# Selected keys projected in the loop over landing token tiles, and the low squared rows ahead of the down splits in the first FFN chunk

### Which function is being tuned?

```python
def hybrid_mixer(u, w_in, pos_k, w1k, w2k, pos_v, w1v, w2v, sinks, w_branch_a, w_branch_b, w_out):
    q_a, kc, vc, ks, vs, kw, vw, g_a, q_b, k_b, v_b, gate_a, gate_b = jnp.split(u @ w_in, split_offsets(), axis=-1)
    ...
    y_a = o_a.reshape(B, S, NSA_Q) @ w_branch_a
    y_b = o_b.reshape(B, S, SWA_Q) @ w_branch_b
    merged = jax.nn.sigmoid(gate_a) * y_a + jax.nn.sigmoid(gate_b) * y_b
    return merged @ w_out

# layer, with x of 1024 tokens x 1024 channels, float32
h = layer_norm(alpha * x + hybrid_mixer(x, ...), ln1_g, ln1_b)
ff = jnp.square(jax.nn.relu(h @ w_up)) @ w_down          # 1024 -> 4096 -> 1024
h = layer_norm(alpha * h + ff, ln2_g, ln2_b)
```

### What does the change do?

The weights of compressed keys, compressed values and selected keys land together in five pieces of one, one, two, two and two token tiles, in places of their own (`f_raw`, `f_hi`, `f_lo`) instead of in the ring; the units `kv0` to `kv3` and `ks` are gone. The loop over landing token tiles makes three products in place of two, and all high-times-high ones first. The selected keys stay in their PSUM banks 5 and 6 until the window keys are projected, and all eight copies of them are then made. Other PSUM banks, and the order of some VectorE work ahead of the values, are moved to fit. The filler products after the first two parts are 4 and 2 in place of 6 and 6. In the first FFN chunk the high and low parts of the squared rows come ahead of the splits of `down1` on ScalarE and of `down0` and `down1` on VectorE.

```diff
@@ -83,9 +83,14 @@
 GELU_IN = (2.0 / np.pi) ** 0.5
 
 
-UNITS = ([(f"kv{i}", 2, 2 * P) for i in range(KT // 2)] + [("kb", KT, P)]
+
+
+FIRST_COLS = (COL_KC, COL_VC, COL_KS)
+FIRST = [(0, 1), (1, 2), (2, 4), (4, 6), (6, 8)]
+FIRST_OF = [i for i, (k0, k1) in enumerate(FIRST) for _ in range(k0, k1)]
+UNITS = ([("kb", KT, P)]
          + [(f"q{i}", KT // 2, HALF) for i in range(4)] + [(f"v{i}", KT // 2, VALUE_COLS) for i in range(2)]
-         + [(f"cmp_w1_{i}", CT // 2, CMP_HIDDEN) for i in range(4)] + [("kw", KT, P), ("ks", KT, P)]
+         + [(f"cmp_w1_{i}", CT // 2, CMP_HIDDEN) for i in range(4)] + [("kw", KT, P)]
          + [(f"gate{i}", KT // 2, HALF) for i in range(8)]
          + [(f"branch{i}", 2, D_MODEL) for i in range(4)] + [(f"out{i}", 2, D_MODEL) for i in range(4)]
          + [("up0", KT // 2, HALF), ("up1", KT // 2, HALF)]
@@ -93,7 +98,7 @@
             ([(f"up{2 * j + 2}", KT // 2, HALF), (f"up{2 * j + 3}", KT // 2, HALF)] if j + 1 < FC else [])
             + [(f"down{2 * j}", 2, D_MODEL), (f"down{2 * j + 1}", 2, D_MODEL)]])
 U = {name: n for n, (name, _, _) in enumerate(UNITS)}
-INPUT_READ = U["ks"]
+INPUT_READ = U["kw"]
 LATE = U["branch0"]
 
 
@@ -101,7 +106,7 @@
 LAST = len(UNITS) - 1
 QUERIES_AT = 194
 WINDOW_KEYS_AT, TURNS_AT = 147, 77
-RAW_RING = ([(3 + 8 * i, 0, LAST) for i in range(5)] + [(67, INPUT_READ + 6, LAST), (WINDOW_KEYS_AT, U["out0"], LAST)]
+RAW_RING = ([(3 + 8 * i, 0, LAST) for i in range(5)] + [(67, U["gate4"], LAST), (WINDOW_KEYS_AT, U["out0"], LAST)]
             + [(107, U["out1"], LAST), (115, U["out2"], LAST), (QUERIES_AT, U["out3"], LAST)]
             + [(TURNS_AT + 16 * i, U["up3"], LAST) for i in range(2)] + [(177, U["up3"], LAST)])
 HI_RING = ([(43 + 8 * i, 0, LAST, 0) for i in range(3)] + [(169 + 8 * i, 0, U["q3"], 0) for i in range(2)]
...
@@ -227,8 +232,8 @@
         if kind in ("scores", "maxima", "exp", "sums", "scale"):
             u, r = PARTS[n]
             first_slc = u["number"] == KV
-            return {"scores": {"maxima": n if n == KV * R else n - 1, "piece": HIDDEN_PIECES, "ks_low": 4 * KV if first_slc else 0,
-                               "kw_low": n > KV * R, "cmp_low": u["kind"] == "wc"},
+            return {"scores": {"maxima": n - 1, "piece": HIDDEN_PIECES, "ks_low": 4 * KV if first_slc else 0,
+                               "kw_low": n >= KV * R, "cmp_low": u["kind"] == "wc"},
                     "maxima": {"scores": n + 1, "turn": TURNED_BEFORE[u["number"]]},
                     "exp": {"maxima": n + 1, "exp_table": 1}, "sums": {"exp": n + 1}, "scale": {"sums": n + 1}}[kind]
         if kind in ("turn", "high", "low", "weigh"):
@@ -239,10 +244,9 @@
                     "weigh": {"low": n + 1, "ks_low": 4 * KV, "out": u["step"] if u["opens"] and i == 0 else 0}}[kind]
         gate = n - HIDDEN_PIECES
         return {"project_kw": lambda: {"piece": HIDDEN_PIECES, **split(U["kw"], 1)},
-                "project_ks": lambda: {"project_kw": 1, **split(U["ks"], 1)},
                 "out_part": lambda: {"weigh": STEP_END[n] + 1, "out": n}, "out": lambda: {"out_part": n + 1},
                 "o_high": lambda: {"out": n + 1}, "o_low": lambda: {"o_high": n + 1},
-                "ks_high": lambda: {"project_ks": n // (2 * KV) + 1},
+                "ks_high": lambda: {"project_kw": 1},
                 "ks_low": lambda: {"ks_high": 2 * KV * (n // (2 * KV) + 1)},
                 "kw_high": lambda: {"project_kw": 1}, "kw_low": lambda: {"kw_high": 1},
                 "hidden_out": lambda: {"piece": HIDDEN_PIECES}, "gelu_cube": lambda: {"hidden_out": 1},
@@ -250,7 +254,7 @@
                 "gelu_turn": lambda: {"gelu_end": 1}, "gelu_turned": lambda: {"gelu_turn": 1},
                 "compress": lambda: {"gelu_turned": 1}, "cmp_high": lambda: {"compress": 1},
                 "cmp_low": lambda: {"cmp_high": 1},
-                "piece": lambda: {"project_ks": 2 * (gate >= 0), **split(PIECE_UNITS[n // 4], n % 4 // 2),
+                "piece": lambda: {"project_kw": gate >= 0, **split(PIECE_UNITS[n // 4], n % 4 // 2),
                                   "hidden_out": gate >= 0, "gate_out": max(0, gate) // KT},
                 "exp_table": lambda: {"gelu_tanh": 1}, "sigmoid": lambda: {"exp": len(PARTS), "gate_out": 2 * (n + 1)},
                 "gate_out": lambda: {"piece": HIDDEN_PIECES + KT * (n + 1), "compress": 1},
...
@@ -325,6 +329,9 @@
     w_hi = [sb(f"w_hi{i}", at, [P, UNIT], F32R) for i, (at, _, _, _) in enumerate(HI_RING)]
 
 
+    f_raw = sb("f_raw", 194, [P, KT, len(FIRST_COLS) * P])
+    f_lo = sb("f_lo", 194, [P, KT, len(FIRST_COLS) * P], F32R)
+    f_hi = sb("f_hi", 147, [P, KT, len(FIRST_COLS) * P], F32R)
     x_raw = sb("x_raw", 67, [P, KT, SEQ])
...
@@ -396,13 +403,13 @@
 
         return ps[:, bank:bank + 2, :].rearrange("p a b -> p (a b)")
 
-    KC_BANK, VC_BANK, KB_BANK, Q_BANK, HIDDEN_BANK = 0, 2, 4, (5, 6), 7
-    QT_BANK = {"swa": 4, "nsa": 7}
-    GT_BANK, CMP_BANK, KW_BANK, KS_BANK = 4, 4, 2, 5
+    KC_BANK, VC_BANK, KB_BANK, Q_BANK, HIDDEN_BANK = 0, 2, 4, (7, 4), 7
+    QT_BANK = {"swa": 7, "nsa": 4}
+    GT_BANK, CMP_BANK, KW_BANK, KS_BANK = 4, 4, 0, 5
     IDLE_BANK = 7
 
     VT_BANK = 0
-    VALUES = [((3,), 5), ((4,), 6), ((0, 1, 2), 1), ((5,), 2), ((6,), 0), ((7,), 1)]
...
@@ -547,7 +557,7 @@
         return float(np.float32(-HEAD_DIM ** -0.5 / slope(mixer, head)))
 
     def score_row(number):
-        return wide(number % 2 if number < KV * R else 2 * (number % 2))
+        return wide(2 + number % 2 if number < KV * R else 2 * (number % 2))
...
@@ -627,8 +637,9 @@
 
 
         for part, (k, cols) in enumerate(X_PARTS):
-            if part == 0 or (k % 2 == 0 and k > 0):
-                load_unit(U["kv0"] + k // 2)
+            k0, k1 = FIRST[FIRST_OF[k]]
+            if k == k0 and cols.start == 0:
+                sp.dma_start(f_raw[:, k0:k1, :], first_weights[FIRST_OF[k]]).then_inc(f_loaded[FIRST_OF[k]], 16)
...
@@ -762,8 +773,10 @@
 
 
         for part, (k, cols) in enumerate(X_PARTS):
-            if part == 0 or (k % 2 == 0 and k > 0):
-                split(U["kv0"] + k // 2)
+            k0, k1 = FIRST[FIRST_OF[k]]
+            if k == k0 and cols.start == 0:
+                act.wait_ge(f_loaded[FIRST_OF[k]], 16)
+                act.activation(f_hi[:, k0:k1, :], f_raw[:, k0:k1, :], ACT.Copy).then_inc(f_hi_ready, 1)
             act.wait_ge(x_loaded[part], 16)
...
@@ -866,10 +879,8 @@
                 gate_out(n)
             elif kind == "ks_high":
                 half, copy = divmod(n, 2 * KV)
-                if half == 0:
-                    act.wait_ge(selected_half_done, 1)
-                else:
-                    act.wait_ge(unit_done, U["ks"] + 1)
+                act.wait_ge(unit_done, INPUT_READ + 1)
+                act.wait_ge(own_copied, 2)
                 keys_high("slc", KS_BANK + half, [copy], half)
             elif kind == "kw_high":
                 act.wait_ge(unit_done, U["kw"] + 1)
@@ -941,9 +952,12 @@
             square(j)
             if j > 0:
                 split(U[f"down{2 * j}"])
+            else:
+                hidden_high(j)
             if j < FC - 1:
                 split(U[f"down{2 * j + 1}"])
-            hidden_high(j)
+            if j > 0:
+                hidden_high(j)
             if j + 2 < FC:
                 split(U[f"up{2 * j + 4}"])
         split(U[f"down{2 * FC - 1}"])
@@ -1008,8 +1022,11 @@
 
         dve.memset(idle[:, :], 0.0).then_inc(idle_ready, 1)
         for part, (k, cols) in enumerate(X_PARTS):
-            if part == 0 or (k % 2 == 0 and k > 0):
-                split(U["kv0"] + k // 2)
+            k0, k1 = FIRST[FIRST_OF[k]]
+            if k == k0 and cols.start == 0:
+                dve.wait_ge(f_hi_ready, FIRST_OF[k] + 1)
+                dve.tensor_tensor(f_lo[:, k0:k1, :], f_raw[:, k0:k1, :], f_hi[:, k0:k1, :],
+                                  ALU.subtract).then_inc(f_lo_ready, 1)
             dve.wait_ge(xh_ready, part + 1)
...
@@ -1018,12 +1035,13 @@
         dve.tensor_scalar(sink_neg[:, :], sink_row[:, :], -1.0, None, ALU.mult).then_inc(sink_neg_ready, 1)
         dve.wait_ge(query_in, 16)
         dve.tensor_scalar(seen[:, :], query[:, :], float(CMP_LEN - 1), None, ALU.is_ge).then_inc(seen_ready, 1)
-        for name in ("q0", "q1", "q2", "q3"):
+        for name in ("q0", "q1", "q2"):
             split(U[name])
-        dve.wait_ge(unit_done, U["kb"])
+        dve.wait_ge(first_done, 1)
         blocks(0)
+        keys_low("swa", KB_BANK)
+        split(U["q3"])
         split(U["v0"])
-        keys_low("swa", KB_BANK)
         split(U["v1"])
         blocks(1)
         blocks_low(0)
@@ -1242,10 +1260,13 @@
         for j in range(FC):
             if j + 1 < FC:
                 split(U[f"up{2 * j + 3}"])
+            if j == 0:
+                hidden_low(j)
             split(U[f"down{2 * j}"])
             if j + 1 < FC:
                 split(U[f"down{2 * j + 1}"])
-            hidden_low(j)
+            if j > 0:
```

(97 more changed lines are left out.)

### What does the profiler show before the change?

The page is one execution under the profiler, slowest core; times in us unless marked ns, Lnnn a source line. Parts: engine busy times, 40 slices in busy tenths (PEclk is TensorE's granted clock), DMA queues, the critical chain, the costliest instruction groups (busy, mean ns, idle before and its releaser), DMA issues.

```text
span 306.9 us, 4130 instructions; the slowest of 8 cores (302.1 to 306.9 us)
## 1 busy us (share of the span) xinstructions
PE 290.3 (95%) x1466; PEld 237.3 (77%) x1466; DVE 250.5 (82%) x375; ACT 211.3 (69%) x329; POOL 45.3 (15%) x55
## 2 busy tenths in 40 slices
PE   8999996999999999999999999989799999999991
PEld 3588876999998887688878776657588888888880
DVE  2469779997986789999997995588979889889496
ACT  3475586466678598989799965319939779779430
POOL 4003000035011411883362000000000000000000
PEclk9999997999999999999999999999899999999998
DMA  7999698024693078403948999999999999996001
GB/s 156 295 332 337 252 296 294 0 68 140 247 294 144 0 218 304 167 0 140 265 147 230 303 345 334 347 333 349 332 348 317 303 345 345 342 325 240 0 2 68
DMA packets 14949, 71.37 MB, mean 233 GB/s; under 512 B 1424, under 2 KB 1696, under 8 KB 8528
## 3 DMA queue, kind: packets, MB, share of 16 engines
q1 hardware_dynamic: 14624, 70.36, 69.2%
q0 software_dynamic: 304, 0.74, 1.0%
HBM read 70.57 MB, written 0.52 MB: 232 GB/s over the span
## 4 chain that ended last, share of the span: by engine, by line
PE 69%; DVE 22%; DMA 5%; issue 2%; ACT 2%; POOL 1%; SPq 0%; DVEq 0%
PE ps L1270 44%; DVE w_lo L963 7%; PE ps L1318 7%; PE ps L1593 4%; PE ps L1471 3%; DVE cx_raw L999 3%; PE ps L1458 3%; PE ps L1443 2%; DMA w_raw<-w_q 2%; DMA x_raw<-x_t 2%; DVE pt_lo L1105 2%; DVE p_wc L1089 2%; DVE cx_lo L1005 1%; PE ps L1667 1%; DVE k_slc L971 1%
## 5 line engine op out<-in xcount | busy, mean ns | idle before, releaser
L963 DVE TENSOR_TENSOR w_lo<-w_raw,w_hi 128x1024 fp32r<-128x1024 f32 (+3 forms) x122 | 133.8, 1141 | 16.7 <-ACT w_hi L732 15.8
L732 ACT ACTIVATE w_hi<-w_raw 128x1024 fp32r<-128x1024 f32 (+3 forms) x122 | 113.2, 981 | 11.8 <-DMA w_raw<-w_q 7.3
L1270 PE MATMUL ps<-w_hi,u_hi 128*128 128x512 f32 (+1 forms) x68 | 26.3, 387 | 1.8 <-DVE u_lo L1239 1.8
L1270 PE MATMUL ps<-w_lo,u_hi 128*128 128x512 f32 (+1 forms) x68 | 26.3, 387 | 0.0
L1270 PE MATMUL ps<-w_hi,u_lo 128*128 128x512 f32 (+1 forms) x68 | 26.3, 387 | 0.0
L1105 DVE TENSOR_TENSOR pt_lo<-ps,pt_hi 128x512 fp32r<-128x512 f32 (+1 forms) x32 | 21.2, 684 | 2.8 <-ACT pt_hi L832 2.6
L1270 PE MATMUL ps<-w_hi,turned_hi 128*128 128x512 f32 x56 | 22.5, 402 | 0.0
L1270 PE MATMUL ps<-w_hi,turned_lo 128*128 128x512 f32 x56 | 21.9, 391 | 0.0
L1270 PE MATMUL ps<-w_lo,turned_hi 128*128 128x512 f32 x56 | 21.8, 390 | 0.0
L832 ACT ACTIVATE pt_hi<-ps 128x512 fp32r<-128x512 f32 (+1 forms) x32 | 18.1, 596 | 1.9 <-PE ps L1458 1.7
L1270 PE MATMUL ps<-w_hi,xh 128*128 128x256 f32 (+3 forms) x56 | 18.7, 334 | 0.1
(11 more groups left out here) (198 smaller groups left out, 657.5 us busy)
## 6 DMA issues: line engine op xcount, KB each, us to landing
w_raw<-w_up SPq DMA_DIRECT2D x16, 1024.0 KB, 18.0
w_raw<-w_down SPq DMA_DIRECT2D x16, 1024.0 KB, 19.4
w_raw<-w_gate SPq DMA_DIRECT2D x8, 1024.0 KB, 7.6
w_raw<-w_q SPq DMA_DIRECT2D x4, 1024.0 KB, 9.5
w_raw<-w_cmp_w SPq DMA_DIRECT2D x4, 1024.0 KB, 7.7
w_raw<-w_branch SPq DMA_DIRECT2D x4, 1024.0 KB, 6.9
w_raw<-w_out SPq DMA_DIRECT2D x4, 1024.0 KB, 14.2
x_raw<-x_t SPq DMA_DIRECT2D x7, 512.0 KB, 12.0
```

The lines of the kernel that those rows point to most:

```text
L732: act.activation(hi_of(n)[:, tiles], unit(w_raw, RAW_SLOT, n)[:, tiles], ACT.Copy).then_inc(w_hi_ready, 1)
L963: dve.tensor_tensor(lo_of(n)[:, tiles], unit(w_raw, RAW_SLOT, n)[:, tiles], hi_of(n)[:, tiles], ALU.subtract).then_inc(w_lo_ready, 1)
L1270: done = pe.matmul(to, stat, moving[columns], start=first and n == 0, stop=last and n == 2)
```

### How long did it take before?

| what | value |
|---|---|
| median of 3 runs | 308.59 us (308.42 to 309.58) |
| profiled execution | 308.71 us |
| its span, slowest core (of 302.1 to 306.9) | 306.9 us |
| TensorE busy | 290.3 us (95%) |
| VectorE busy | 250.5 us (82%) |
| ScalarE busy | 211.3 us (69%) |
| DMA over the span | 232 GB/s |
| shares of the chain that ended last | PE 69%, DVE 22%, DMA 5%, issue 2%, ACT 2% |

### What did the forecast say?

The prediction took TensorE to bound the kernel where the change acts, with VectorE becoming the limit in the attention part: 308.6 - 4.0 (attention part) - 1.7 (first FFN chunk) = 302.9 us, range 299.8 to 306.3.

### Faster or slower?

Run time went up by 2.3%.

The changed kernel takes 316.53 us against 309.58 us for the kernel before on the same chip, a ratio of 1.0227 (95% interval 1.0201 to 1.0253): slower by 2.3%, where 302.9 us was forecast. (In experiments 3 and 5 some cores ran much of most executions at a granted clock of about 0.8; there only the cores or executions at the usual clock are compared.)

What follows compares the result with a forecast made beforehand.

Steps and rivals of the forecast that it cites:

- TensorE reaches the attention part about 5.2 us later: End of value projections: loop ends about 10 us later, 4.8 us comes back before the values, leaving 5.2 us.
- What the larger early loads gave back: Loop over landing token tiles: slightly larger early loads give back 0.4 us of the 1.4 us gained by filling waits.
- The wait of 2.99 us ahead of the values: Before the values: TensorE's 2.99 us wait for low weights of the value projection comes back.
- the 1.8 us to get back: Stretch before the values: TensorE's clock of 0.93 there, worth about 1.8 us of 26.2, comes back.
- the 11.0 us of products taken out of the attention part are gained: Attention part: TensorE skips 11.0 us of selected-key products, about 5.8 us gained by its work alone, 4.0 us kept.
- The 2.64 and 3.35 us of VectorE's idle time: VectorE idle to 107 us and from 118 us; it can bring forward only some gate splits there.
- the way to the other side: Attention part: VectorE uses none of its idle time, part ends 5.2 us later, 312.1 us; slower by over 0.5%: 0.06.
- the low squared rows ahead of the down splits gain 1.7 us: First FFN chunk: with low squared rows ahead of down-weight splits, about 1.7 us of TensorE's wait goes.
- The wait of 1.78 us: First FFN chunk: TensorE waits 1.78 us for low squared rows, which VectorE writes after eight weight splits.

Runs made afterwards that it cites:

- experiments 3 and 5: 3: changed kernel, selected keys projected from first channel tile only, median 327.7 us; 5: changed kernel, two gate units' splits and pieces moved ahead, median 330.29 us.

### Why was the prediction wrong?

**Forecast: TensorE reaches the attention part about 5.2 us later.** Nearly right. The 48 products more in the loop are 10.9 us at 0.227 us each, and the loop ended 10.2 us later by the median of the cores, as forecast, and 12.0 us later on the slowest core, which also waited 2.7 us for its second half tile of tokens. What the larger early loads gave back (0.4 us in the forecast) no run shows by itself. The wait of 2.99 us ahead of the values went, and the clock of 0.93 there became 1.00. But that clock was the slowest core's: five of the eight cores had 1.00 from 40 to 90 us in the kernel before as well, and so had none of the 1.8 us to get back. The median core copied the hidden row of the compression at 90.0 us instead of 83.9, 6.1 us later.

**Forecast: the 11.0 us of products taken out of the attention part are gained, less what VectorE cannot keep up with, for a net gain of 4.0 us.** This is the step that failed. Nothing was gained. From the hidden row to the merge of the branches the kernel before takes 97.6 us and the changed one 98.2 us (medians of the cores). The kernel before with 42 of these 48 products simply left out takes 97.5 us there and 309.14 us in all, 1.0022 (1.0000 to 1.0044) times the time before. TensorE was busy 96.33 of 97.60 us in that part, yet it was not the limit where these products stood. When they went, idle time took most of their place, as waits for the low parts of the compressed values and selected keys and for the turned GELU row, and slower products took the rest. With the 42 products gone from the kernel before, TensorE was busy 5.49 of 11.00 us from 96 to 107 us and its granted clock was 0.69 there. In the changed kernel it was busy 5.48 of 11.00 us from 107 to 118 us, at 0.78. Of the 10.9 us taken out of the changed kernel's attention part, TensorE's busy time shows only 6.05 us as gone (core 2), since the products that stayed ran at a mean clock of 0.95 where it had been 1.00; its idle time rose by 7.25 us, and the part became 1.2 us longer. The forecast had neither the waits nor the clock. What a fuller TensorE there would give back was not tried.

VectorE has about 87.5 us of work in the part and ScalarE about 83 us, each engine in one fixed order with waits for the others, and this work stayed. The 2.64 and 3.35 us of VectorE's idle time were read as time that could be squeezed out. Over the whole part VectorE was idle for 10.1 us before, 9.7 us with the 42 products left out and 10.8 us in the changed kernel, so none of it was. Behind the first selected score row TensorE was busy nearly all the time again (69.66 of 72.70 us in the changed kernel, 63.37 of 64.40 before). Whether TensorE, VectorE or a link between the engines holds the length there was not isolated.

**The main cause of the slowdown** is therefore the later arrival at the attention part, 6.1 us of the 8.0 us that the end of the FFN came later, kept whole. The kernel before with nothing but 26 filler products ahead of the value groups, which made the hidden row 5.3 us later, took 313.16 us, and was 5.3 us later at the merge and at the end of the FFN as well. The changed kernel with its front put back (no selected-key products in the loop, the queries in their own banks, the last query split ahead of the compressed blocks), and with all else as changed, took 310.29 us, 1.0053 times the time before instead of 1.0227.

What of the 6.1 us belongs to the added products alone stays open. With 42 of the 48 left out and the rest of the front as changed, TensorE waited 5.8 us at full length for the low sliding keys, since a query bank is now shared with them. The four undisturbed cores reached the hidden row at 89.2 us, against 89.6 for the same cores with the products. So the wait alone makes the kernel late; the products without the wait were not tried.

**Forecast as the way to the other side: the later arrival is kept, 312.1 us.** This is the mechanism that came true. It was given too little weight. It forecast a loss of 3.5 us, and the stages show 8.0 us at the end of the FFN. The difference is what the FFN did not return (1.7 us), 0.9 us more of arrival, 0.6 us in the attention part, and 1.3 us behind the merge. There the loads come into it. The weight loads are issued in one order, each when its slot is free, and the first up weights were issued at 178.8 us where it had been 165.0. ScalarE splits them between its copies of the two halves of the merged row. In the changed kernel, slowest core, its timeline reads:

```profile
192.10 0.60 ACT L911 ACTIVATE turned<-ps 128x512 f32<-128x512 f32 x1 [3.59 <-PE ps L1568]
199.77 2.00 ACT L743 ACTIVATE w_hi<-w_raw 128x1024 fp32r<-128x1024 f32 x2 [7.08 <-DMA w_raw<-w_up]
201.68 0.58 ACT L911 ACTIVATE turned<-ps 128x512 f32<-128x512 f32 x1
```

The copy at 201.68 us needed nothing of the 7.08 us of DMA wait ahead of it, but stood behind it in the queue. The Trainium skill states in "TensorE: Matmul & The Clock Gate", section "Architectural detail: the array is 16× 32×32, not 1× 128×128", that the queues of ScalarE and VectorE are strictly first in, first out; these rows agree. The delay at this point was 9.1 us where it had been 6.7 at the merge, and TensorE waited for this copy: 1.5 us on the slowest core, 0.3 to 1.1 us on three others, and not at all on the other four or on any core of the kernel before. That these waits are part of the remaining 1.3 us is argued and was not tried by itself. The last stretch of the chain, 27.85 us of DMA for down weights, is no sign of a loss: behind it TensorE waited 0.3 us.

**Forecast: the low squared rows ahead of the down splits gain 1.7 us.** The wait of 1.78 us went, and a wait of 1.38 us for the low rows of the next chunk came, behind twelve splits in a row on VectorE. With the swap undone the kernel took 315.40 us, 1.0245 (1.0218 to 1.0271) times the time before, no more than with it. The term was about zero: work was moved on an engine that had none of it less to do.

### What carries over to other kernels?

An engine that is busy 99% of a stretch need not set its length at every point of it. The work to be taken out may stand just where the engine would otherwise wait, and then idle time and a lower clock take its place. Before moving work off such an engine, leave that work out and time it; here one run with the products gone would have shown that there was nothing to gain. Look too at what comes later: a stage that is reached 7.1 us sooner is no gain when work skipped on the way is done behind it. And here a stretch that several engines run from fixed lists shifted as a whole, so what was added ahead of it was paid in full.

### What was not expected of the hardware?

The cores of one execution differ at the very start. The second half of the first token tile reached ScalarE between 6.23 us (core 7) and 10.21 us (core 0, the slowest) in the changed kernel; in the kernel before it came at 7.37 us on core 0 and 9.50 us on core 7. On core 0 of the changed kernel TensorE idled 2.7 us for it, and its granted clock from 12.2 to 16.0 us was 0.74 against 1.00 on cores 1, 3 and 7. Core 7 of the kernel before idled 1.7 us at the same place and kept 1.00. The Trainium skill ("TensorE: Matmul & The Clock Gate", section "Part 1: The HAM clock gate (the "warmup" mystery)") names a clock of 1.2 GHz after idling and 2.4 GHz after activity, and the rows of core 0 agree with the direction. Core 0 ended its loop at 43.8 us, where the others ended theirs between 40.7 and 42.4, and its span of 314.7 us was the longest.
